# Deferred ring refills, GLA states on ScalarE's queue, and two weight families laid out in contiguous pieces, in a two-layer diffusion trunk

**Profiler page.** One profiled execution on the slowest core, in us unless ns is written; L12 is line 12 of the kernel. 1 busy time (PEld: TensorE's weight loads), 2 busy tenths in 40 slices (PEclk: granted clock), 3 DMA queues, 4 the chain that ended last, 5 costly groups with the idle time before them and its releaser, 6 DMA issues. The chain is left out here.

```text
span 2796.9 us, 48095 instructions
## 1 busy us (share of the span) xinstructions
PE 2448.1 (88%) x20558; PEld 2006.6 (72%) x20559; DVE 948.5 (34%) x1682; ACT 715.5 (26%) x1156; POOL 286.0 (10%) x454
## 2 busy tenths in 40 slices
PE   5999668979799999979996799775989999999992
PEld 4555458868799999945555688765987444999992
DVE  1633226653522222227413466431121000232125
ACT  1142232242422122131412422332121000232124
POOL 3400002211200000100000121012011000111102
PEclk8999879999999999989997899986999999999996
DMA  8122340023323223131222400312765232999793
GB/s 213 53 61 60 81 128 6 3 62 91 92 78 87 61 76 98 46 83 53 60 60 65 122 6 3 84 38 106 211 197 148 75 92 58 272 271 267 224 241 118
DMA packets 535287, 290.46 MB, mean 104 GB/s; under 512 B 22226, under 2 KB 528436, under 8 KB 535091
## 3 DMA queue, kind: packets, MB, share of 16 engines
q1 hardware_dynamic: 519280, 265.32, 35.2%
q0 software_dynamic: 15520, 22.11, 2.4%
q10 hardware_dynamic: 291, 0.10, 0.0%
HBM read 289.56 MB, written 29.36 MB: 114 GB/s over the span
## 5 line engine op out<-in xcount | busy, mean ns | idle before, releaser
L2586 PE MATMUL psum<-h_after,ring 128*128 128x128 f32 (+3 forms) x2816 | 481.7, 335 | 12.5 <-ACT h_after L2653 5.8
L2586 PEld LDWEIGHTS psum<-h_after,ring 128*128 128x128 f32 x2816 | 395.5, 195 | 98.6 <-issue 96.9
L2602 PE MATMUL psum<-u_closing,ring 128*128 128x128 f32 (+3 forms) x1408 | 236.6, 331 | 0.8 <-DMA ring<-in_moe_w_down_dram 0.8
L768 PE MATMUL psum<-h_after,ring 128*128 128x512 f32 (+1 forms) x832 | 228.3, 437 | 7.6 <-PEq L595 7.6
L768 PE MATMUL psum<-h_first,ring 128*128 128x512 f32 (+1 forms) x832 | 228.1, 437 | 5.0 <-PEq L595 5.0
L2602 PEld LDWEIGHTS psum<-u_closing,ring 128*128 128x128 f32 x1408 | 193.6, 191 | 43.0 <-issue 42.8
L2734 DVE TENSOR_TENSOR u_closing<-work_closing,psum 128x640 f32<-128x640 f32 x88 | 72.3, 822 | 406.2 <-PE psum L2586 403.4
L768 PEld LDWEIGHTS psum<-h_after,ring 128*128 128x128 f32 x832 | 126.9, 192 | 108.7 <-issue 108.2
L768 PEld LDWEIGHTS psum<-h_first,ring 128*128 128x128 f32 x832 | 126.7, 192 | 106.0 <-issue 105.5
L1974 PE MATMUL psum<-ffn_trunk_high,ffn_weights_high 128*128 128x320 f32 x704 | 162.4, 312 | 9.6 <-DVE ffn_trunk_low L2375 9.5
L1974 PE MATMUL psum<-ffn_trunk_low,ffn_weights_high 128*128 128x320 f32 x704 | 161.2, 311 | 0.0
(11 more groups left out here) (569 smaller groups left out, 3670.6 us busy)
## 6 DMA issues: line engine op xcount, KB each, us to landing
ring<-in_w_ada_dram SPq DMA_DIRECT2D x96, 512.0 KB, 5.4
ring<-in_moe_w_gate_dram SPq DMA_DIRECT2D x88, 512.0 KB, 5.0
ring<-in_moe_w_up_dram SPq DMA_DIRECT2D x88, 512.0 KB, 5.0
ring<-in_moe_w_down_dram SPq DMA_DIRECT2D x64, 704.0 KB, 7.3
ring<-in_w_in_dram SPq DMA_DIRECT2D x52, 512.0 KB, 3.8
ring<-in_ffn_w_gate_dram SPq DMA_DIRECT2D x22, 512.0 KB, 3.8
ring<-in_ffn_w_up_dram SPq DMA_DIRECT2D x22, 512.0 KB, 3.8
ring<-in_ffn_w_down_dram SPq DMA_DIRECT2D x16, 704.0 KB, 4.4
```

Source lines behind the costliest of these rows:

```text
L768: ins = nc.tensor.matmul(psum[0:m, n % 4, c0:c1], w[:, k, :], h[:, k, c0:c1], start=(k == 0), stop=(k == KD - 1))
L2586: ins = nc.tensor.matmul(psum[:, i % 4, c0:c1], w[:, k, :], h[:, k, c0:c1], start=(k == 0), stop=(k == KD - 1))
L2602: ins = nc.tensor.matmul(psum[:, m % 4, c0:c1], w[:, k, :], hidden[k][:, c0:c1], start=(k == 0), stop=(k == FT - 1))
```

**Timings so far.**

| what | value |
|---|---|
| time, median of 3 (lowest to highest) | 2796.71 us (2792.39 to 2796.8) |
| profiled execution: own time, span | 2798.65 us, 2796.9 us |
| TensorE busy (share of the span) | 2448.1 us (88%) |
| VectorE, ScalarE, GpSimd busy | 948.5, 715.5, 286.0 us |
| packets and bytes moved | 535287 packets, 290.46 MB |
| packets under 2 KB | 528436 |
| mean granted TensorE clock | 0.93 |

**Reference program.**

```python
...
def _gla_chunk(q, k, v, log_a, s0):
    """Chunked GLA: S_t = diag(a_t) S_{t-1} + k_t v_t^T, o_t = q_t^T S_t.
    q,k,log_a (B,H,T,DK), v (B,H,T,DV), s0 (B,H,DK,DV); all float32."""
    b, h, t, _ = q.shape
    n = t // CHUNK
    ch = lambda a: a.reshape(b, h, n, CHUNK, a.shape[-1])
    q, k, v, log_a = ch(q), ch(k), ch(v), ch(log_a)
    cum = jnp.cumsum(log_a, axis=3)
    tot = cum[:, :, :, -1]
    qe = q * jnp.exp(cum)
    ke = k * jnp.exp(-cum)
    kd = k * jnp.exp(tot[:, :, :, None] - cum)
    mask = jnp.tril(jnp.ones((CHUNK, CHUNK), bool))
    att = jnp.where(mask, jnp.einsum('bhncd,bhnsd->bhncs', qe, ke), 0.0)
    o = jnp.einsum('bhncs,bhnse->bhnce', att, v)
    upd = jnp.einsum('bhncd,bhnce->bhnde', kd, v)

    def step(s, inp):
        dec, u = inp
        return dec[..., None] * s + u, s

    s_fin, s_in = lax.scan(step, s0, (jnp.moveaxis(jnp.exp(tot), 2, 0), jnp.moveaxis(upd, 2, 0)))
    o = o + jnp.einsum('bhncd,nbhde->bhnce', qe, s_in)
    return o.reshape(b, h, t, -1), s_fin
...
def _swiglu(h, w_gate, w_up, w_down):
    return (jax.nn.silu(h @ w_gate) * (h @ w_up)) @ w_down

def _moe(h, router, w_gate, w_up, w_down):
    """Top-2-of-8 SwiGLU experts, softmax over the selected logits; experts evaluated densely."""
    b, t, d = h.shape
    xt = h.reshape(b * t, d)
    logits = (xt @ router).astype(jnp.float32)
    top_v, top_i = lax.top_k(logits, TOP_K)
    probs = jax.nn.softmax(top_v, axis=-1)
    combine = jnp.einsum('nk,nke->ne', probs,
                         jax.nn.one_hot(top_i, N_EXPERTS, dtype=jnp.float32)).astype(h.dtype)
    out = jnp.zeros_like(xt)
    for e in range(N_EXPERTS):
        out = out + combine[:, e:e + 1] * _swiglu(xt, w_gate[e], w_up[e], w_down[e])
    return out.reshape(b, t, d)

def _layer(x, mod, p, ffn, s0_gla, s0_gdn, latent):
    sh1, sc1, g1, sh2, sc2, g2 = jnp.split(mod, 6, axis=-1)
    m, st_gla, st_gdn = _mixer(x * (1 + sc1) + sh1, p, s0_gla, s0_gdn, latent)
    x = _layer_norm(ALPHA * x + g1 * m, p['ln1_g'], p['ln1_b'])
    f = ffn(x * (1 + sc2) + sh2)
    x = _layer_norm(ALPHA * x + g2 * f, p['ln2_g'], p['ln2_b'])
    return x, st_gla, st_gdn
...
    for l in range(DEPTH):
        p = dict(w_in=w_in[l], w_out=w_out[l], conv_w=conv_w[l], conv_b=conv_b[l],
...
        mod_ctx = (jax.nn.silu(c_ctx) @ w_ada[l] + b_ada[l])[None, None, :]
        mod_lat = (jax.nn.silu(c) @ w_ada[l] + b_ada[l])[:, None, :]
        y_p, s_gla, s_gdn = _layer(y_p, mod_ctx, p, ffn, zero_gla, zero_gdn, False)
        gla_states.append(s_gla.astype(x_prompt.dtype))
        gdn_states.append(s_gdn.astype(x_prompt.dtype))
        y_s, _, _ = _layer(y_s, mod_lat, p, ffn, state_gla[:, l].astype(f32), state_gdn[:, l].astype(f32), True)
...
```

**Change tried.** The last late group of a stage is refilled at the start of the next stage instead of at the end of its own. One of the two late groups of the state stage moves to the stage before it (called "turns"), ahead of that stage's own products. The loads and stores of GLA's states go from SyncE's queue to ScalarE's, and the wait for the stores to one stage later. In the DeltaNet stage the first late group goes ahead of the head sums. The host lays out `w_ada`, `moe_w_gate`, `moe_w_up` and `moe_w_down` so that one piece of 128 columns is one contiguous stretch of DRAM, 4 KB for each partition (5.5 KB in the down projection); the other weights stay as they are.

```diff
...
@@ -219,6 +219,12 @@
 
             return w[:, c:c + n].rearrange("(k p) n -> p k n", p=P)
 
+        def weight_block(w, c, n=P):
+
+            if len(w.shape) == 4:
+                return w[c // P]
+            return column_block(w, c, n)
+
         def ring_view(s, k, n=P):
             return ring[:, s, 0:k * n].rearrange("p (k n) -> p k n", n=n)
 
@@ -230,9 +236,9 @@
         ada_blocks = [(l, m) for l in range(DEPTH) for m in range(6 * KD)]
 
 
-        LATE_PLAN = (("mixing", 0, dict(states=2, gla_norm=2, gdn=2, gdn_norm=2)),
+        LATE_PLAN = (("mixing", 0, dict(turns=1, states=1, gla_norm=2, gdn=2, gdn_norm=2)),
                      ("closing1", 0, dict(closing1=2)), ("closing2", 0, dict(closing2=2)),
-                     ("mixing", 1, dict(states=2, gla_norm=2, gdn=2, gdn_norm=2)))
+                     ("mixing", 1, dict(turns=1, states=1, gla_norm=2, gdn=2, gdn_norm=2)))
         late_in, late_base = {}, []
         for _, at_layer, counts in LATE_PLAN:
             for place, n in counts.items():
@@ -279,10 +285,8 @@
             wg, wu, wd = a["moe_w_gate"][l // 2], a["moe_w_up"][l // 2], a["moe_w_down"][l // 2]
             if i < 2 * FT:
                 w = (wg, wu)[i % 2]
-                c = (i // 2) * P
-                return w[bass.ds(e, 1), :, c:c + P].rearrange("a (k p) n -> p (a k) n", p=P), KD
-            c = (i - 2 * FT) * P
-            return wd[bass.ds(e, 1), :, c:c + P].rearrange("a (k p) n -> p (a k) n", p=P), FT
+                return w[bass.ds(e, 1), i // 2].rearrange("a p k n -> p (a k) n"), KD
+            return wd[bass.ds(e, 1), i - 2 * FT].rearrange("a p k n -> p (a k) n"), FT
 
         def load_block(eng, n):
 
@@ -507,15 +511,29 @@
 
             def __init__(self):
                 self.kept, self.turned, self.added = (sem(f"late_{n}") for n in ("kept", "turned", "added"))
+                self.unfilled = []
 
             def place(self, l, name):
                 return late_in.get((name, l), [])
 
             def load(self, sp, l, name):
-                for g in self.place(l, name):
-                    for n in range(late_base[g], late_base[g] + PER):
-                        if n + RING < len(flat):
-                            load_block(sp, n + RING)
+
+
+                self.load_rest(sp)
+                *now, last = self.place(l, name)
+                for g in now:
+                    self.refill(sp, g)
+                self.unfilled = [last]
+
+            def load_rest(self, sp):
+                for g in self.unfilled:
+                    self.refill(sp, g)
+                self.unfilled = []
+
+            def refill(self, sp, g):
+                for n in range(late_base[g], late_base[g] + PER):
+                    if n + RING < len(flat):
+                        load_block(sp, n + RING)
 
             def region(self, g):
                 return bank(5 + 2 * (g % 2))
@@ -737,6 +755,7 @@
             with nc.Block() as block:
                 @block.sync
                 def _(sp):
+                    late.load_rest(sp)
                     load_ahead(sp, ("in", l))
 
                 @block.tensor
@@ -965,10 +984,19 @@
             std = tmp[:, :, :].rearrange("p a t -> p (a t)")[:, J * CW:(J + 1) * CW]
             jobs = [(v[j], v_tok[:, :, j * P:(j + 1) * P]) for j in range(J)] + \
                    [(kd[z][j], kd_tok[:, :, z, j * P:(j + 1) * P]) for z, j in PAIRS]
+            (ahead,), (later,) = late.place(l, "turns"), late.place(l, "states")
             with nc.Block() as block:
+                @block.sync
+                def _(sp):
+                    late.load(sp, l, "turns")
+
                 @block.tensor
                 def _(pe):
+                    late.products(pe, ahead)
+
                     def turn(i):
+                        if i == 0:
+                            pe.wait_ge(late.kept.sem, late.kept.at(ahead + 1))
                         if i >= 2:
                             pe.wait_ge(copied[i % 2].sem, copied[i % 2].at(i // 2))
                         for t in range(TT):
@@ -1027,6 +1055,7 @@
                         nc.scalar.activation(jobs[i][1], psum[:, 2 + i % 2, 0:T].rearrange("p (t n) -> p t n", n=P),
                                              ACT.Copy).then_inc(copied[1].sem, copied[1].up())
 
+                    late.keep(act, ahead)
                     for j in range(J):
                         act.wait_ge(centred.sem, centred.at(j + 1))
                         nc.scalar.activation(sq[j], conv[:, j, 0:CW], ACT.Square).then_inc(squared.sem, squared.up())
@@ -1060,21 +1089,23 @@
                 at = i * (NCH // 2) + n // 2
                 c = at % 8 * DK
                 return bank(((0, 1, 2), (3, 4, 6))[n % 2][at // 8])[:, c:c + DK]
-            later = late.place(l, "states")
             orders = {0: (list(range(CC)), list(range(CC, NCH))), 1: (list(range(CC))[::-1], list(range(CC, NCH))[::-1])}
             with nc.Block() as block:
                 @block.sync
                 def _(sp):
+                    late.load(sp, l, "states")
+
+                @block.scalar
+                def _(act):
                     for z, j in PAIRS:
-                        sp.dma_start(S[:, z, j, orders[z][1][0], :],
-                                     a["state_gla"][0, l, z, 2 * j:2 * j + 2].rearrange("h d e -> (h d) e"))\
-                                         .then_inc(state_in.sem, state_in.up(16))
-                    late.load(sp, l, "states")
-                    sp.wait_ge(states.sem, states.at(4 + 4 * NCH - 4))
+                        act.dma_start(S[:, z, j, orders[z][1][0], :],
+                                      a["state_gla"][0, l, z, 2 * j:2 * j + 2].rearrange("h d e -> (h d) e"))\
+                                          .then_inc(state_in.sem, state_in.up(16))
+                    late.keep(act, later)
+                    act.wait_ge(states.sem, states.at(4 + 4 * NCH - 4))
                     for z, j in PAIRS:
-                        sp.dma_start(out["gla"][0, l, z, 2 * j:2 * j + 2].rearrange("h d e -> (h d) e"),
-                                     final[:, z, j, :]).then_inc(state_out.sem, state_out.up(16))
-                    sp.wait_ge(state_out.sem, state_out.at(64))
+                        act.dma_start(out["gla"][0, l, z, 2 * j:2 * j + 2].rearrange("h d e -> (h d) e"),
+                                      final[:, z, j, :]).then_inc(state_out.sem, state_out.up(16))
 
                 @block.tensor
                 def _(pe):
@@ -1088,17 +1119,9 @@
                                                        kd_tok[r0:r0 + CHUNK, n // 2, z, c:c + DK],
                                                        v_tok[r0:r0 + CHUNK, n // 2, c:c + DK], start=True, stop=True)
                         ins.then_inc(updates.sem, updates.up())
-                    for g in later:
-                        late.products(pe, g)
-                        if g > later[0]:
-                            late.turn(pe, g - 1)
-                    for g in later[-1:]:
-                        late.turn(pe, g)
-
-                @block.scalar
-                def _(act):
-                    for g in later:
-                        late.keep(act, g)
+                    late.turn(pe, ahead)
+                    late.products(pe, later)
+                    late.turn(pe, later)
 
                 @block.vector
                 def _(dve):
@@ -1120,8 +1143,8 @@
                                     in1=update(i, n), op0=ALU.mult, op1=ALU.add)
                                 ins.then_inc(states.sem, states.up())
                         dve.wait_ge(states.sem, states.n)
-                    for g in later:
-                        late.add(dve, g)
+                    late.add(dve, ahead)
+                    late.add(dve, later)
 
 
             scores, masked, outs, kept = (sem(f"gla_{n}", l) for n in ("scores", "masked", "outs", "kept"))
@@ -1129,6 +1152,11 @@
             att = att[:, 0:4 * 512].rearrange("p (b h c) -> p b h c", b=4, h=H)
             o = [v[j] for j in range(J)]
             with nc.Block() as block:
+                @block.sync
+                def _(sp):
+                    late.load_rest(sp)
+                    sp.wait_ge(state_out.sem, state_out.at(64))
+
                 @block.tensor
                 def _(pe):
                     def attend(t):
@@ -1292,6 +1320,7 @@
                             .then_inc(norm_scalar_step.sem, norm_scalar_step.up())
                     act.wait_ge(norm_vector_step.sem, norm_vector_step.at(2))
                     nc.scalar.activation(beta, beta, ACT.Sigmoid).then_inc(norm_scalar_step.sem, norm_scalar_step.up())
+                    late.keep(act, here[0])
                     for i in range(2 * J):
                         act.wait_ge(norm_tensor_step.sem, norm_tensor_step.at(2 + i))
                         nc.scalar.activation(tmp[:, i, :], psum[:, i, 0:T], ACT.Ln, bias=eps_col[:, 1:2])\
@@ -1300,8 +1329,6 @@
```

(31 more changed lines are left out.)

**Forecast.** TensorE was taken as busy 88% of the span, with little bound by bytes. Savings of 20.5 us per layer, 41 for two, plus 3 at the start and 2 in the experts, sum to 46 of 2796.7; forecast 2752, 8 in 10 within 2732 to 2772.

**Effect.** New time over old: 0.9868, so faster.

The changed kernel takes 2760.18 us (median; 2749.82 to 2765.53) against 2796.76, a ratio of 0.9868 with an interval of 0.9833 to 0.9903: 36.6 us less.

What follows compares the result with a forecast made beforehand.

Steps and rivals of the forecast that it cites:

- State stage, 9 us a layer: End of the state stage: with stores on ScalarE's queue and waits later, about 4 of 12.9 us remain, 9 saved per layer.
- Moved group in the turns stage, 2.5 us a layer lost: Head of the turning stage: the group moved there costs about 2.5 us back per layer, at most 3.64.
- GLA norm stage, 4.5 us: First norm stage of each layer: contiguous pieces, deferred refill and shorter waits at group and barrier save about 4.5 us.
- Second norm stage, 4.5 us: Second norm stage of each layer: the same shorter waits for second group and barrier save about 4.5 us.
- DeltaNet stage, 5 us: DeltaNet norm stage of each layer: contiguous pieces, deferred refill and the earlier first group save about 5 us.
- Start 3 us, experts 2 us: Outside the mixing stages: 3 us saved at the start, 2 in the experts, where faster transfers alone give little.
- The way to a slower kernel: Experts' transfers: if 128 long runs per piece move slower than 1024 short ones, at 217 GB/s, 2842 us; slower 0.04.

Runs made afterwards that it cites:

- schedule alone: The changed kernel with the weights and their loads as before, leaving deferred refills, moved groups and states on ScalarE's queue: 2774.49 us, ratio 0.9926.

**Why the prediction came out near the time, and where its terms missed.**

The main cause of the gain of 36.6 us is the contiguous layout: alone it takes 29 us off (ratio 0.9910, interval 0.9879 to 0.9940), and measured beside the whole change it is within 0.1% of it (2763.18 against 2760.43 us). It acts on the ends of the mixing stages, where SyncE issues four pieces in 2.09 us in place of 4.02 and the barrier behind layer 0's GLA norm stage falls from 3.4 to 1.8 us, and on the waits for the pieces (there 2.62 us in place of 4.13), which move at 399 GB/s in place of 291 where they saturate the queue, at the start. The schedule alone takes 21 us off, on the same stage ends: the seven mixing stages besides the scan sum to 273.0 us before, 243.1 with the layout alone, 242.6 with the schedule alone and 244.6 with both (241.1 in a second execution). Two remedies for one wait are not added. In each of these, 12 to 16 us of the gain are TensorE's own busy time (168.8 us before, 153.1 to 156.6 with the remedies): the same products at a higher granted clock. That this follows from the shorter waits is likely, but no run changes the clock alone, so it is not shown. The start and the experts gain by the layout only (in the profiled execution 5.3 and 3.7 us; with the schedule alone 0.6 and 0.4).

The forecast was 2752 us by a sum of 46 us, of which 41 in the mixing stages (2796.7 less 46 is 2750.7); the time was 2760. Where the forecast put the waits, stage ends that SyncE's queue holds, was right. It did not say which half of the change pays, and it had no term for the time of an issue or for the clock. That the sum came near the time is partly luck: in the profiled execution, itself 4.8 us faster than the median, the mixing stages gave 28.4 us where 41 were forecast, and the start and the experts 9.0 where 5 were. Its terms:

- **State stage, 9 us a layer.** Measured 4.8 and 5.9. The end of the stage was read rightly: from the recurrence's end to the next products 2.3 us are left of 12.9. The step that failed is the start: the forecast put no cost on loading the cached states from ScalarE's queue, beside the refill. The deferred refill of the stage before now moves 2 MB at the same time, and the recurrence waits 10.00 us for the states in place of 4.22. With the refill held until the states had landed the wait was 3.72 us and the stage lost 9.4 and 10.9 us, the forecast's term. The Trainium skill, DMA: Bandwidth & Descriptors, section "Issuing engines are not separate DMA queues", says that DMAs from different engines run on the same 16 DMA engines and interleave; the trace agrees, 3.72 us alone and 10.00 beside the refill on the same issuing engine.
- **Moved group in the turns stage, 2.5 us a layer lost.** Measured 0.8 in both layers against the kernel before. Beside the layout alone on one chip, the whole change's stage is 2.8 and 2.4 us longer (25.0 and 24.9 against 22.3 and 22.6), which is the forecast's term. Against the kernel before part of it was hidden, as the stage's own first eight products, in layer 0 4.07 us there, took 2.67 behind the moved group.
- **GLA norm stage, 4.5 us.** Measured 4.5 and 4.2. In layer 0 the barrier fell by 2.9 and the second group's wait by 1.2, from 4.13 to 2.95; in layer 1 the barrier fell by 1.6, and 2.0 are the stage's products at a granted clock of 1.00 in place of 0.71.
- **Second norm stage, 4.5 us.** Measured 1.8 and 2.2. The forecast spoke of a wait of 4 to 6 us for the second group; the rows that it read have 4.13 in the GLA norm stage and 5.93 in the DeltaNet stage. Here the transfer's wait (2.94 us before) ends while ScalarE and VectorE still work on the norm, and six of the stage's eight refills are `w_out` pieces, whose runs the change leaves short; only the barrier was to be had.
- **DeltaNet stage, 5 us.** Measured 2.3 and 2.9. The forecast counted the earlier first group as a gain. Its last two pieces are refilled only at the head of this stage, so TensorE waits 4.49 us for them, and the head sums start 8.5 us into the stage in place of 0.8. With the head sums put first again the stage lost 4.0 and 4.5 us, and the stage behind it 2.0 and 2.3 more, these at a granted clock of 1.00 in place of 0.74 and 0.72.
- **Start 3 us, experts 2 us.** Measured 5.3 and 3.7 in the profiled execution. In the five other executions with the layout the start gained 2.4 to 4.0, the experts 6.0 to 6.7 and in one 13.9. At the start the pieces came at 399 GB/s in place of 290, but TensorE's first product, which waits for a small input, came 2.4 us later (17.7 us in place of 15.3). In the experts TensorE set the pace for the most part, as was said: a window of narrow experts has 92 products in 10 us before and after.
- **The way to a slower kernel**, long runs that move slower than short ones, did not come about: 399 GB/s against 291.

This is one window of the changed kernel's narrow experts; before, such a window had 92 products, 290 GB/s and a DMA share of 1.20 (instructions in brackets, then granted clock, DMA share, GB/s at the end):

```profile
2430.00:2440.00 10.00, 10.00 (x92) 10.00 (x91) 2.46 (x3) 2.02 (x3) 0.00 (x0) 1.00 0.83 300
```

The DMA engines that were full are now 0.83 busy with the same products done, so in such a window the layout frees engine time that TensorE cannot use.

At the head of the narrow experts it could. These are lines of the first narrow expert, the first two before, the last two with the change:

```profile
2399.20 25.34 PE L2586 MATMUL psum<-h_after,ring 128*128 128x128 f32 x224 [0.53 <-DMA ring<-in_moe_w_gate_dram]
2425.38 19.89 PE L2602 MATMUL psum<-u_closing,ring 128*128 128x128 f32 x176 [0.84 <-DMA ring<-in_moe_w_down_dram]
```

```profile
2344.32 39.54 PE L2622 MATMUL psum<-h_after,ring 128*128 128x128 f32 x352 [2.15 <-DVE h_after L2764]
2383.70 19.82 PE L2638 MATMUL psum<-u_closing,ring 128*128 128x128 f32 x176
```

Before, TensorE waited there for pieces, and its products took 61.8 us from first to last; with the change they took 59.2 without such a wait. With the schedule alone the waits remain (1.12 and 1.33 us), so it is the layout that takes them away. Another 2.5 us went from the wait ahead of a wider expert's second batch of products (1.52 us in place of 4.02; 3.99 with the schedule alone).

What stays open: why that wait fell, and why the experts' gain with the layout was 13.9 us in one execution, where the second expert waited 1.14 us at its head in place of 6.25, and 3.7 to 6.7 in the other five.

**What to carry to other kernels.**

When a stage's end is held by the engine that issues transfers, see first how long a burst of issues takes: laying the data out so that a transfer is one long run for each partition halved it here, and then the reordering saved nothing more that the runs could resolve. Before deferring bulk transfers to the next stage, look at what that stage loads at its head and what it uses first: the refill stretched the wait for four small loads beside it from 3.7 to 10 us, and a product moved ahead stood in front of the stage's own chain waiting for its data. Do not add the savings of two changes that shorten the same wait. And when a stage gets shorter, see how much of it is the engine's own busy time: here some 12 of 28 us were the same products at a higher granted clock.

**What the hardware showed beyond expectation.**

The DMA engines moved 512-byte runs at 291 GB/s and 4 KB runs at 399 to 401 GB/s in stretches where the queue was always full. The Trainium skill, DMA: Bandwidth & Descriptors, section "Specifications", puts the least transfer for line rate at 512 bytes; here 512-byte runs stayed 27% under the long ones, and the measurement decides.

The scan of the DeltaNet runs the same instructions in all kernels, and took from 181.8 to 193.6 us between executions, longer where its granted clock was lower; why one execution is granted less than another is not shown (the windows of one scan each, of the changed kernel and of the second execution with the layout alone):

```profile
1552.50:1735.05 182.55, 168.30 (x3551) 154.00 (x3552) 119.68 (x304) 49.60 (x151) 37.89 (x50) 0.98 0.02 4
```

```profile
406.59:600.21 193.62, 178.38 (x3550) 163.44 (x3551) 120.01 (x304) 49.39 (x150) 37.60 (x50) 0.92 0.02 4
```

VectorE's busy time is the same to 0.4 us, TensorE's grew by 10. The two scans together took 365.1 to 384.5 us in the eight profiled executions, and a gain of 5 us in a stage is seen in the stage's rows and not in the medians.
